# The two layers of the second block as one hardware loop over layers, in an fp32 two-block transformer on one core

## The diff under test

The Python loop `for l in range(2)`, which writes out both layers of the second block, becomes a hardware loop of two trips on ScalarE, TensorE and VectorE. The MLP's loop then stands inside it. So that both trips have one form, layer 0 starts with two weight blocks side by side, as layer 1 did; for the parity of banks and slots the first layer of the first block gets the same form: the gate projection and the first head's query and key projection run side by side, and the two pieces of modulation work that stood between and behind the halves of the latter (`ada(0)`, `ada(1)`) stand behind both.

```diff
@@ DiffCounts @@
+    def per_layer(self, engine):
+        if engine == "pe":
+            return [(self.exps_done, 52), (self.combined, 80), (self.low_ready, 20), (self.raw_done, 46),
+                    (self.operands_ready, 20), (self.values_ready, 20), (self.output_done, 8), (self.diag_ready, 8)]
+        if engine == "act":
+            return [(self.maxima_ready, 56), (self.turned_ready, 24), (self.scaled, 8)]
+        return [(self.scored, 104), (self.exps_done, 52), (self.high_done, 160), (self.raw_done, 46),
+                (self.output_done, 8), (self.roots_done, 8)]
@@ tiles of one layer @@
+SECOND_TILES = ((1, 10 + MLA_TILES + 16 + DIFF_TILES + 16 + MEM_TILES + 26 + 8), (3, 16), (1, 8 + 2))
@@ ScalarE @@
         for h in range(ML_HEADS):
-            point = used_beside_ada(2, point)
+            if h == 0:
+                used(2)
+                tiles.skip(ada_tiles(0) + ada_tiles(1))
+                point = 2
+            else:
+                point = used_beside_ada(2, point)
...
-        for l in range(2):
+        with loop(2, SECOND_TILES, 162, 192 - 104 - 10, 18 + 2 * KT + 2, 0, diff_counts.per_layer("act")) as l:
             act.wait_ge(v["layer_used"], 1 + l)
@@ TensorE @@
         rms_stats(ALL_SEGS, 0)
-        project_first(ALL_SEGS)
+        project_first(ALL_SEGS, ALL_SEGS)
         point, weighed = 0, Count(2 + ML_GIVEN)
         for h in range(ML_HEADS):
-            w, before = arriving()
+            if h > 0:
+                w, before = arriving()
             for j, (t0, n) in enumerate(ALL_SEGS):
-                project(w, slice(0, P), H, t0, n, before=None if j else before)
+                if h > 0:
+                    project(w, slice(0, P), H, t0, n, before=None if j else before)
                 ada(point)
                 point += 1
...
-        for l in range(2):
+        with loop(2, SECOND_TILES, 162, SECOND_READY, 0, diff_counts.per_layer("pe")):
...
-            if l == 0:
-                project_first(X_SEGS)
-                project_block(H, X_SEGS)
-            else:
-                project_first(X_SEGS, X_SEGS)
+            project_first(X_SEGS, X_SEGS)
             project_block(H, X_SEGS)
@@ VectorE @@
-                ada(point)
-                point += 1
                 if h > 0:
+                    ada(point)
+                    point += 1
                     (normed, gated)[j](h - 1)
                 elif j == 0:
                     gates_summed()
             if h == 0:
+                ada(0)
+                ada(1)
+                point = 2
                 gates_ended()
...
-        for l in range(2):
+        with loop(2, SECOND_TILES, 192 + 2 * KT - 72 - 32 + 3 - 8, 0, links=8192, more=diff_counts.per_layer("dve") + [(spread, 7)]) as l:
             dve.wait_ge(v["layer_loaded"], 64 + 16 * l)
```

More of the change, by code:

```diff
@@ L334, in norm_scratch @@
     return [M[:, at + TOK * i:at + TOK * (i + 1)] for i in range(3)]
+DIFF_TILES = 6 + 8 * 13 - 2 - 2 + 2
+MLA_TILES = 3 + 8 * 9 - 1 - 3 + 1
+MEM_TILES = 3 * 7 + 3
+SECOND_READY = 22 + 2 + 2 + 2 + KT + 2 + 8 + 4 * 8 + 2
+SECOND_TILES = ((1, 10 + MLA_TILES + 16 + DIFF_TILES + 16 + MEM_TILES + 26 + 8), (3, 16), (1, 8 + 2))
 SINE_TILES = (2, 3, 4, 5)
```

## The program it belongs to

```python
# first block, layer 0
q, k, v, o, g, gb, gc, u = jnp.split(h @ w_in, splits, axis=-1)
# modulation of the first block
mod_x = jnp.split((silu_c @ ada_w[layer] + ada_b[layer])[:, None, :], 6, axis=-1)

# second block: what each of its two layers computes (l = 0, 1)
z = h @ w_in[l]                    # latents, queries, keys, values, 3 gates of 1024
mla  = attention over latents      # 8 heads, RMS norms, rotary parts
diff = p1 - lambda * p2 attention  # 8 heads, 2 x 64
mem  = attention to 256 memory tokens  # 4 heads of 128
y = sum_i sigmoid(gate_i) * (branch_i @ w_branch[l, i]) @ w_out[l]
h = layernorm(alpha * h + y)
h = layernorm(alpha * h + square(relu(h @ w1[l])) @ w2[l])
```

## Baseline

| what | us |
|---|---|
| median of three runs | 4250.93 |
| runs | 4250.6, 4250.93, 4252.0 |
| the profiled execution | 4252.0 |
| its span in the profile | 4250.1 |
| PE busy | 3956.1 (93%) |
| DVE busy | 2089.5 (49%) |
| ACT busy | 1500.1 (35%) |
| POOL busy | 1649.3 (39%) |

### One profiled run, no edit

The page is one execution under the profiler, slowest core; times in us unless marked ns, Lnnn a source line. Parts: engine busy times, 40 slices in busy tenths (PEclk is TensorE's granted clock), DMA queues, the critical chain, the costliest instruction groups (busy, mean ns, idle before and its releaser), DMA issues.

```text
span 4250.1 us, 59437 instructions
## 1 busy us (share of the span) xinstructions
PE 3956.1 (93%) x20764; PEld 3346.1 (79%) x20764; DVE 2089.5 (49%) x3374; ACT 1500.1 (35%) x2430; POOL 1649.3 (39%) x2044
## 2 busy tenths in 40 slices
PE   7899889999988979999999999899989999998997
PEld 6788788999977767888676688788866767887886
DVE  5555654322347765235737723532367476235235
ACT  2222222111236543222645534322246455333223
POOL 1111133333321105566243345466632433555565
PEclk9899999999989989999999999999999999999998
DMA  5333211111110002222121122233221211322232
GB/s 184 124 134 120 85 55 45 65 59 64 60 45 26 24 10 94 95 97 95 50 75 55 49 86 94 72 98 99 94 65 40 75 50 60 97 91 76 95 98 89
DMA packets 92746, 328.30 MB, mean 77 GB/s; under 512 B 10240, under 2 KB 12544, under 8 KB 92544
## 3 DMA queue, kind: packets, MB, share of 16 engines
q1 hardware_dynamic: 90928, 323.61, 23.2%
q10 hardware_dynamic: 1616, 1.90, 0.2%
HBM read 323.38 MB, written 2.10 MB: 77 GB/s over the span
## 4 chain that ended last, share of the span: by engine, by line
issue 65%; POOL 35%; POOLq 1%
POOL Wl L259 35%; POOLq L254 0%; POOLq L256 0%; POOLq L259 0%; POOLq L140 0%; POOLq L253 0%; POOLq L3368 0%
## 5 line engine op out<-in xcount | busy, mean ns | idle before, releaser
L259 POOL TENSOR_TENSOR Wl<-raw,Wh 128x256 fp32r<-128x256 f32 x2040 | 1649.1, 839 | 2600.3 <-ACT Wh L365 2599.8
L365 ACT ACTIVATE Wh<-raw 128x1024 fp32r<-128x1024 f32 x510 | 540.1, 1059 | 1722.1 <-PE psum L1108 1690.4
L1106 PE MATMUL psum<-Hh,Wh 128*128 128x512 f32 (+1 forms) x2704 | 1033.4, 382 | 53.6 <-DVEq L1969 18.7
L1107 PE MATMUL psum<-Hl,Wh 128*128 128x512 f32 (+1 forms) x2704 | 1014.8, 375 | 0.0
L1108 PE MATMUL psum<-Hh,Wl 128*128 128x512 f32 (+1 forms) x2704 | 1013.2, 375 | 0.0
L1106 PE MATMUL psum<-Gh,Wh 128*128 128x512 f32 (+3 forms) x2032 | 750.9, 370 | 26.1 <-DVEq L1969 16.4
L1107 PE MATMUL psum<-Gl,Wh 128*128 128x512 f32 (+3 forms) x2032 | 745.0, 367 | 0.0
L1108 PE MATMUL psum<-Gh,Wl 128*128 128x512 f32 (+3 forms) x2032 | 744.5, 366 | 0.0
L1106 PEld LDWEIGHTS psum<-Hh,Wh 128*128 128x128 f32 x2704 | 518.3, 192 | 152.1 <-issue 58.3
L1108 PEld LDWEIGHTS psum<-Hh,Wl 128*128 128x128 f32 x2704 | 517.4, 191 | 71.2
L1107 PEld LDWEIGHTS psum<-Hl,Wh 128*128 128x128 f32 x2704 | 518.5, 192 | 68.9 <-issue 1.9
(11 more groups left out here) (339 smaller groups left out, 4732.7 us busy)
## 6 DMA issues: line engine op xcount, KB each, us to landing
raw<-in_wstream SPq DMA_DIRECT2D x510, 512.0 KB, 3.4
stage<-in_ada SPq DMA_DIRECT2D x80, 512.0 KB, 4.4
M<-in_ada SPq DMA_DIRECT2D x16, 512.0 KB, 5.7
X<-in_xT SPq DMA_DIRECT2D x1, 2048.0 KB, 14.8
out<-X SPq DMA_DIRECT2D x8, 256.0 KB, 2.0
X<-in_ctxT SPq DMA_DIRECT2D x1, 1024.0 KB, 9.9
M<-in_memT ACTq DMA_DIRECT2D x1, 1024.0 KB, 5.5
M<-in_axial ACTq DMA_DIRECT2D x1, 512.0 KB, 3.7
```

The costliest lines, as they stand in the source:

```text
L259: pool.tensor_tensor(Wl[:, s, c], raw[:, s, c], Wh[:, s, c].bitcast(F32), ALU.subtract).then_inc(w_low, 1)
L365: act.activation(Wh[:, s], raw[:, s], ACT.Copy).then_inc(v["w_high"], 1)
L1106: pe.matmul(dst, a[0], b[0], start=first, stop=False)
L1107: pe.matmul(dst, a[0], b[1], start=False, stop=False)
```

## Expected

The prediction took TensorE as busy for 93% of the span, its remaining idle time where the change acts mostly waiting for VectorE. It summed 4250.9 + 13 + 3 + 2 - 3 = 4266 us, between 4249 and 4288.

## Measured

The kernel now needs 1.1% more time.

The changed kernel took 4296.6 us (median of four runs, 4290.5 to 4300.4) against 4250.8 us before: a ratio of 1.0109, interval 1.0097 to 1.0121, so about 46 us slower. The profiled execution took 4291.95 us with a span of 4290.0 us, 39.9 us above the span before.

The account below looks back on a forecast made before the run.

Parts of the forecast that it names:

- the first layer, which was forecast to gain 3 us: First block's first layer: side-by-side projections fill perhaps 5 us of gaps, late gate sums keep part; minus 3 us.
- gaps of 1 us a tile: First projection: TensorE advances at VectorE's pace with gaps of 1.0 us a tile; side by side, perhaps 5 us filled.
- the late gate sums: First projection: gate sums reach VectorE later and their chain keeps part of the gain, leaving minus 3 us.
- The loop's register work: Second block's loop: two 40 ns register operations per VectorE tile wait, plus ScalarE's and TensorE's own; 13 and 3 us.
- 13 us to VectorE: Second block: six to eight unhidden VectorE waits a head, about 0.5 us in each of 26 heads; 13 us.
- 3 us to ScalarE and TensorE: Second block: their register work at hand-overs, and the remaining norms and memory heads, may add 3 us.
- The pair of weight blocks at the start of the second block: Second block, layer 0: two blocks side by side free both weight slots at once; plus 2 us.
- the longest single wait from the other layer: Second block, layer 1: longest wait for GpSimd's low part, 2.5 us, behind the same form; basis for plus 2 us.
- The prediction's way to the other side: Whole kernel: register operations all fall beside running operations, first projection keeps 5 us and more; 4241 us.

## Afterwards

### Why the prediction was wrong

The prediction said 4266 us, a loss of 15, and at most 4288; the loss was 46 us, of which the change to the first layer of the first block alone made 24.

**The main cause is the first layer, which was forecast to gain 3 us.** With that part of the change alone the kernel took 4276.5 us against 4252.6 us. The prediction saw that running the gate projection and the first query and key projection side by side would fill gaps of 1 us a tile, and they were filled. The step that failed is what comes behind them. The two projections take all four PSUM banks; both end together at the last feature tile, and VectorE begins on the gates at 70.23 us instead of 67.99 us. It was busy 17.98 of the 21 us from 71 to 92 us in the kernel before, and 18.49 after, so it had little room to answer sooner. TensorE then waits 6.13 us for the first bank. Next, the modulation work is a round trip: TensorE's products, VectorE's sum, TensorE's columns. Before, half a projection stood between products and columns; after, nothing does, and VectorE's sum stands behind the gate sums and two rounds of splitting. VectorE took the sum at 91.24 us instead of 79.69. The prediction did not ask what TensorE would do meanwhile: it waited 12.75 us. The prediction named the late gate sums, but priced them as part of a gain.

**The idle time costs twice, through TensorE's clock.** TensorE was granted half clock (1.2 GHz) for 68.3 us from 73.7 us on; before, it was at full clock from 66.6 to 97.3 us and only then had 20.5 us of half clock. In that stretch the 32 modulation products take 1.93 us instead of 1.08, and the 128-column products of the values projection follow each other every 0.21 us instead of 0.11 us. The Trainium skill, "TensorE: Matmul & The Clock Gate", Part 1, gives the gate that follows TensorE's own activity these two levels and none between; the trace agrees, its stretches are all at 1.00 or 0.50. Of the 23.7 us that the way from the first projection to a later row of four matmuls took longer, 11.4 us were idle time and 12.3 us the lower clock. With the values projection put between products and columns the 12.75 us wait vanished, and TensorE was idle no longer than before on this way (7.8 us against 8.3), but it still ran at half clock for 58.0 us and the kernel took 4266.5 us. With only three banks taken at once TensorE stood idle 5.63 us and its clock fell too, but it was followed by a 384-column projection and back at full clock after 6.8 us: the same later matmul came at 112.86 us, against 112.57 us before and 137.15 us with the whole change. In this kernel, what stood behind the idle time decided the price as much as its length.

**The loop's register work cost some 9 us where 16 were forecast, and mostly not where it was forecast.** The prediction gave 13 us to VectorE, as 0.5 us in each of 26 attention heads whose wait for VectorE shows, and 3 us to ScalarE and TensorE. Between the kernel with the loop and the pair, first layer as before (4270.9 us), and the same one with no loop (4261.6 us) lie 9 us. Writing out VectorE's program again, while the others kept the loop, took that back: the kernel was then 8.7 us over the kernel before beside it, against 18.3 with the full loop and 9.0 with none. So it is right that VectorE's register work costs time, and the 3 us of the other two do not show in the median. But the waits in the 26 heads grew by 3.0 us in all (from 33.8 to 36.8) and not by 13: 0.1 us a head. The rest of the loss is spread over other waits, among them 4.0 us more for GpSimd's low part, which stayed when VectorE was written out and was then made up by shorter waits for VectorE in the memory heads. Why those fell is open, so that the other engines' loops cost nothing is not shown.

The Trainium skill, "Runtime: NRT & Kernel Launch", Instruction fetch mechanics, warns of a stall where a taken branch goes outside the fetched window. The trace bears on it at one place: between the trips ScalarE issues the load of the layer's vectors 3.0 us after its last operation (3147.62 to 3150.64) instead of 0.85 us (3115.81 to 3116.66), and TensorE's wait for GpSimd behind it is 4.29 us instead of 2.48. With VectorE's program written out both are still there (2.9 and 4.01 us), so they are not VectorE's. Whether jump or register set-up makes them is not told apart.

**The pair of weight blocks at the start of the second block was forecast at 2 us.** The mechanism was right: both weight slots come free together, and the next block's low part is late. But it costs two waits, 1.39 and 2.49 us, and the matmuls behind the second run at half clock for 3.4 us: 6.0 us in the trace of the kernel with the pair alone. Its median was 9 us over before (ratio 1.0025, 1.0014 to 1.0035); the other 3 us are not settled. The prediction took the longest single wait from the other layer for the whole.

The sum as measured: 24 us for the first layer, 9 for the pair, 9 for the loop, which is 42 of 46 us. The remaining 4 us are within the intervals of these runs.

The prediction's way to the other side, 4241 us, does not follow from its terms either: 4250.9 us less a gain of 5 is 4246.

### What to carry to other kernels

Before a projection is pulled forward to fill small gaps, count the PSUM banks that it takes and look at the queue of the engine that must free them. If that engine is already busy 85% of the stretch, the gaps only move, and a chain of product, sum and product that had other work in its middle loses it. Idle time on TensorE is paid a second time where the granted clock falls behind it, so read the clock of the stretch that follows too: here it was 6.8 us at half clock in one order of the work and 68.3 us in another. Turning written-out layers into a hardware loop puts register operations ahead of each wait. Here that cost showed on VectorE, for which TensorE waits most: with its program written out and the others looped, some 10 us came back.

### What the runs showed of the hardware

- I had not expected half clock in a stretch without idle time: from 92 to 118 us in the changed kernel TensorE was busy for 26.00 of 26 us, mostly with the 128-column matmuls of the values projection, at a granted clock of 0.50. It rose to full clock at 142.0 us, in the kernel before at 117.8 us, each time within the 384-column projection that follows (begun at 139.24 and 114.66 us).
- A register operation took 40 ns on VectorE's sequencer and 35 ns on ScalarE's. 91 us more of them on VectorE (102.4 against 11.1) cost the kernel about 10 us, by the kernel with VectorE's program written out again; the rest must have lain beside running operations or waits.
